# State-space result kept in SBUF, merge on tiles of every 16th token, expert weights handed over in halves

## The diff under test

The state-space result stays in its SBUF tile, which now outlives the phase; the write to DRAM and the 32 reads are gone. A merge tile is therefore every 16th token of half the sequence (tile t: half t % 2, step t // 2). The other mixers' results and x are read with that stride, and the intermediate x and its norm are kept in this order of positions up to the final store, which writes with the stride. Five small constants of the merge are loaded during the state space. In the expert phase a weight matrix is waited for, and given back, by halves; the two output halves of the down product now advance together.

```diff
+strided = lambda dram, j, l: dram.rearrange("(t p l) d -> t l p d", t=CT, l=L)[j, bass.ds(l, 1)]\
+    .rearrange("a p d -> (a p) d")
...
 # state_space, SyncE
+            for name, tile in merge_consts:
+                sp.dma_start(tile[:], io[name]).then_inc(merge_in, 16)
+            sp.wait_ge(merge_in, 16 * len(merge_consts))
             for e in range(2):
                 bank[e][0].wait_free(sp, QUADS, 0)
-            for t in range(CT):
-                sp.dma_start(y_v[t], y[:, t]).then_inc(y_out, 16)
-            sp.wait_ge(y_out, 16 * CT)
...
 # merge_and_route
-        yb = [sb(f"m_y{j}", [P, GW]) for j in range(2)]
+        yb = lambda j, l: y[:, j:j + 1, bass.ds(l, 1), :].rearrange("p t l w -> p (t l w)")
...
-                sp.dma_start(mix[j][:, 0:3 * GW], at(mix_t, t)).then_inc(mix_in[j], 16)
+                sp.dma_start(mix[j][:, 0:3 * GW], strided(mix_dram, j, l)).then_inc(mix_in[j], 16)
...
-                sp.dma_start(xb[j][:], at(x_t, t)).then_inc(x_in[j], 16)
+                sp.dma_start(xb[j][:], strided(io["x"], j, l)).then_inc(x_in[j], 16)
...
-                load_y(0, 0)
-                load_y(1, 1)
-                for dst, src in SMALL:
-                    sp.dma_start(dst[:], src).then_inc(small_in, 16)
...
 # run_experts, SyncE: final store
-                sp.dma_start(tile_of(out_t, t), fin[n]).then_inc(fin_out[n], 16)
+                sp.dma_start(strided(out_dram, n % 2, l), fin[n]).then_inc(fin_out[n], 16)
...
 # run_experts, VectorE
-                        dve.wait_ge(blocks_through[which], end)
                         for half in range(2):
+                            dve.wait_ge((half_through, blocks_through)[half][which], end)
...
 # run_experts, ScalarE, evac_y
                 bank[DOWN + n].wait_full(act, s, 0)
+                if n == 0:
+                    bank[DOWN + 1].wait_full(act, s, 0)
+                    act.sem_inc(blocks_through[2], 1)
...
                 if n == 1:
-                    act.sem_inc(blocks_through[2], 1)
...
 # run_experts, TensorE
-                pe.wait_ge(w_split, expert * 6 + (2 * which + 2 + RAW))
+                pe.wait_ge(w_split, expert * 6 + (2 * which + 1 + RAW))
                 bank[which].wait_free(pe, s, 0)
...
+                for k in range(KD):
+                    if k == KD // 2:
+                        ins.then_inc(half_through[which], 1)
+                        pe.wait_ge(w_split, expert * 6 + (2 * which + 2 + RAW))
+                    ins = product(b[which], xT_hi[j], xT_lo[j],
...
+                                  k, KD - 1)
+                ins.then_inc(bank[which].full, 1)
...
-                pe.wait_ge(w_split, expert * 6 + (6 + RAW))
+                pe.wait_ge(w_split, expert * 6 + (5 + RAW))
                 pe.wait_ge(hT_lo_ready, s + 1)
                 for n in range(2):
-                    down(s, n, at)
+                    bank[DOWN + n].wait_free(pe, s, 0)
+                for k in range(KF):
+                    if k == KF // 2:
+                        ins.then_inc(half_through[2], 1)
+                        pe.wait_ge(w_split, expert * 6 + (6 + RAW))
+                    for n in range(2):
+                        ins = product(b[DOWN + n], hT_hi, hT_lo,
...
+                                      .rearrange("p a f -> p (a f)"), k, KF - 1)
+                        if k == KF - 1:
+                            ins.then_inc(bank[DOWN + n].full, 1)
```

More of the change, by code:

```diff
@@ L972, in _, with state_space @@
             run_slots(pe, slot, prologue)
+strided = lambda dram, j, l: dram.rearrange("(t p l) d -> t l p d", t=CT, l=L)[j, bass.ds(l, 1)]\
+    .rearrange("a p d -> (a p) d")
 out_factor = lambda k: (1.0, 0.5, 0.5, 0.25)[k // 2]
-def state_space(nc, io, u_dram, y_dram, w_out_hi, w_out_lo, s5):
+def state_space(nc, io, u_dram, u, w_out_hi, w_out_lo, s5, merge_consts, merge_in):
     semaphores = []
@@ L1015, in state_space @@
         oo = [sb(f"oo{j}", [P, QUAD, L, GH]) for j in range(2)]
-        u = sb("u_sb", [P, CT, L, GW])
         y = u
@@ L1041, in state_space @@
         u_in, later_in = sem("s_u_in"), sem("s_later_in")
-        y_out = sem("s_y_out")
         pads_set = sem("pads_set")
@@ L1058, in state_space @@
         u_v = u_dram.rearrange("(t c l) w -> t c l w", c=P, l=L)
-        y_v = y_dram.rearrange("(t c l) w -> t c l w", c=P, l=L)
         QUADS = G // QUAD
@@ L1361, in _, with merge_and_route @@
                     quad(2 * i + j, j)
-def merge_and_route(nc, io, mix_dram, y_dram, x2_dram, xn_dram, logits, w_hi, w_lo, route, plan_consts):
+def merge_and_route(nc, io, mix_dram, y, x2_dram, xn_dram, logits, w_hi, w_lo, route, plan_consts, merge_consts):
     semaphores = []
@@ L1380, in merge_and_route @@
         R = NG + NE
[L1381 to L1385, removed]
+        ident, glu_w, glu_b, w_r, b_r = (dict(merge_consts)[n] for n in ("ident", "glu_w", "glu_b", "w_r", "b_r"))
         g_ffn = sb("m_g_ffn", [P, D])
@@ L1406, in merge_and_route @@
         MIXT, PROD, GLU, LOGIT, XNT = 0, 2, 4, 5, 6
-        small_in, late_in = sem("m_small_in"), sem("m_late_in")
+        gain_in = sem("m_gain_in")
         half_set = sem("m_half_set")
@@ L1411, in merge_and_route @@
         mix_in = [sem(f"m_mix_in{j}") for j in range(2)]
-        y_in = [sem(f"m_y_in{j}") for j in range(2)]
         x2_out = [sem(f"m_x2_out{j}") for j in range(2)]
@@ L1425, in merge_and_route @@
         plan_in, choice = sem("m_plan_in"), sem("m_choice")
-        SMALL = [(ident, io["ident"]), (glu_w, io["glu_w"]), (glu_b, io["glu_b"])]
-        LATE = [(w_r, io["w_r"]), (b_r, io["b_r"]), (g_ffn, io["g_ffn"])]
         tiled = lambda dram: dram.rearrange("(t p) d -> t p d", p=P)
-        x_t, mix_t, y_t, x2_t, xn_t = map(tiled, (io["x"], mix_dram, y_dram, x2_dram[0:SEQ, :], xn_dram))
+        x2_t, xn_t = map(tiled, (x2_dram[0:SEQ, :], xn_dram))
         at = lambda dram, t: dram[bass.ds(t, 1)].rearrange("a p d -> (a p) d")
@@ L1452, in _, with load_mix @@
         def _(sp):
[L1453 to L1457, removed]
+            def load_mix(t, j, l):
                 if not (fixed(t) and t < 2):
@@ L1460, in load_mix, with load_x @@
                         bank[MIXT + k].wait_full(sp, t - 2, 0)
-                sp.dma_start(mix[j][:, 0:3 * GW], at(mix_t, t)).then_inc(mix_in[j], 16)
-            def load_x(t, j):
+                sp.dma_start(mix[j][:, 0:3 * GW], strided(mix_dram, j, l)).then_inc(mix_in[j], 16)
+            def load_x(t, j, l):
                 sp.wait_ge(x2_ready, t + 1)
-                sp.dma_start(xb[j][:], at(x_t, t)).then_inc(x_in[j], 16)
+                sp.dma_start(xb[j][:], strided(io["x"], j, l)).then_inc(x_in[j], 16)
             def prologue():
-                load_y(0, 0)
-                load_y(1, 1)
-                for dst, src in SMALL:
-                    sp.dma_start(dst[:], src).then_inc(small_in, 16)
[L1472 to L1477, removed]
+                load_mix(0, 0, 0)
+                load_mix(1, 1, 0)
+                load_x(0, 0, 0)
+                sp.dma_start(g_ffn[:], io["g_ffn"]).then_inc(gain_in, 16)
                 for name, tile in plan_consts:
@@ L1481, in slot @@
             def slot(t, j, i):
-                if not fixed(t) or t + 3 < TILES:
-                    load_y(t + 3, 1 - j)
                 if has(t + 2):
-                    load_mix(t + 2, j)
+                    load_mix(t + 2, j, i + 1)
                 if has(t + 1):
-                    load_x(t + 1, 1 - j)
+                    load_x(t + 1, 1 - j, i + j)
                 sp.wait_ge(x2_ready, t + 3)
@@ L1525, in square_y @@
             def square_y(t, j, i):
-                act.wait_ge(y_in[j], (i + 1) * 16)
                 if not (fixed(t) and t == 0):
                     act.wait_ge(yin_ready, t)
-                nc.scalar.activation(ysq[:], yb[j][:], ACT.Square, scale=GELU_A ** 0.5).then_inc(ysq_ready, 1)
+                nc.scalar.activation(ysq[:], yb(j, i), ACT.Square, scale=GELU_A ** 0.5).then_inc(ysq_ready, 1)
             def gelu(t):
@@ L1591, in _, with gelu_arg, gelu @@
                 dve.sem_inc(k.free, 1)
-            def gelu_arg(t, j):
+            def gelu_arg(t, j, l):
                 dve.wait_ge(ysq_ready, t + 1)
-                V.scalar_tensor_tensor(yin[:], ysq[:], 1.0, yb[j][:], ALU.add, ALU.mult).then_inc(yin_ready, 1)
-            def gelu(t, j):
+                V.scalar_tensor_tensor(yin[:], ysq[:], 1.0, yb(j, l), ALU.add, ALU.mult).then_inc(yin_ready, 1)
+            def gelu(t, j, l):
                 dve.wait_ge(yth_ready, t + 1)
-                V.scalar_tensor_tensor(gy[j][:], yth[:], 1.0, yb[j][:], ALU.add, ALU.mult).then_inc(gy_ready, 1)
+                V.scalar_tensor_tensor(gy[j][:], yth[:], 1.0, yb(j, l), ALU.add, ALU.mult).then_inc(gy_ready, 1)
             def gate_arg(t):
@@ L1671, in slot @@
                 if has(t + 2):
-                    gelu_arg(t + 2, j)
+                    gelu_arg(t + 2, j, i + 1)
                 if has(t + 1):
```

(55 more changed lines are left out.)

## What the kernel has to compute

```python
y_b = s5_mixer(su, ...)                 # state space, then gelu and a gated linear unit
mix = jnp.concatenate([y_a, y_b, y_c, y_d], axis=-1)
x = x + mix @ w_out[l]
h = rmsnorm(x, norm_ffn_g[l])
x = x + hier_moe(h, ...)                # top-1 group, then top-2 experts in it
return rmsnorm(x, norm_final_g)

def s5_mixer(u, ...):                   # the tail of it
    y = jax.nn.gelu(y.reshape(bsz, seq, GROUP_W))
    return y * jax.nn.sigmoid(y @ glu_w + glu_b)

def hier_moe(h, ...):                   # tokens sorted by expert, padded to blocks of 128
    def run_block(args):
        tb, wb, e = args
        xb = x_ext[tb]
        y = (jax.nn.silu(xb @ w_gate[e]) * (xb @ w_up[e])) @ w_down[e]
        return y * wb[:, None]
```

## Where the time went without the edit

| what | us |
|---|---|
| median of 3 runs | 3790.3 (3786.88 to 3790.46) |
| the profiled execution, its own time | 3791.52 |
| its span in the trace | 3789.6 |
| PE busy | 3584.0 (95%) |
| DVE busy | 2243.6 (59%) |
| POOL busy | 1442.8 (38%) |
| ACT busy | 1357.0 (36%) |

### Its profile

How to read it: one execution, slowest core, us unless ns; L and a number is a source line. 1 busy time by engine, 2 the same in 40 slices (tenths; PEclk the granted TensorE clock), 3 DMA queues, 4 the chain that set the end, 5 groups by cost and what they waited for, 6 DMA issues and landing times. The chain is left out here.

```text
span 3789.6 us, 65496 instructions
## 1 busy us (share of the span) xinstructions
PE 3584.0 (95%) x18643; PEld 2980.5 (79%) x18644; DVE 2243.6 (59%) x4791; ACT 1357.0 (36%) x3097; POOL 1442.8 (38%) x1159
## 2 busy tenths in 40 slices
PE   7999999999996979999968999999999999999998
PEld 6888888888885867888856878887888887888886
DVE  5666666666677755666678455553445476552773
ACT  5544544544443532222222323232233333233332
POOL 1222222222221000000006666665666667665554
PEclk9999999999997889999968999999999999999999
DMA  4110110110101033333317566664657677564664
GB/s 132 34 33 22 33 33 22 33 33 22 33 28 69 23 111 132 126 130 127 131 73 245 177 199 188 189 198 131 193 156 213 182 218 226 172 194 112 208 190 115
DMA packets 176321, 463.10 MB, mean 122 GB/s; under 512 B 18624, under 2 KB 30976, under 8 KB 175744
## 3 DMA queue, kind: packets, MB, share of 16 engines
q1 hardware_dynamic: 145872, 362.84, 28.2%
q0 software_dynamic: 30400, 99.68, 11.1%
HBM read 341.32 MB, written 121.67 MB: 122 GB/s over the span
## 5 line engine op out<-in xcount | busy, mean ns | idle before, releaser
L2173 DVE CAST w_hi<-w_raw 128x2048 fp32r<-128x2048 f32 x192 | 303.5, 1581 | 653.3 <-ACTq L2321 342.5
L2377 PE MATMUL e_bank<-w_hi,e_xT_hi 128*128 x1520 | 615.1, 405 | 39.5 <-DVE w_lo L2175 21.2
L2378 PE MATMUL e_bank<-w_lo,e_xT_hi 128*128 x1520 | 603.3, 397 | 0.0
L2379 PE MATMUL e_bank<-w_hi,e_xT_lo 128*128 x1520 | 603.2, 397 | 0.0
L2175 DVE TENSOR_TENSOR w_lo<-w_raw,w_hi 128x2048 fp32r<-128x2048 f32 x192 | 506.1, 2636 | 6.6
L848 PE MATMUL a_bank<-a_w_hi,a_xT_hi 128*128 128x512 f32 (+1 forms) x1280 | 493.8, 386 | 14.5 <-DVE a_xT_lo L604 10.9
L850 PE MATMUL a_bank<-a_w_hi,a_xT_lo 128*128 128x512 f32 (+1 forms) x1280 | 477.7, 373 | 0.0
L849 PE MATMUL a_bank<-a_w_lo,a_xT_hi 128*128 128x512 f32 (+1 forms) x1280 | 477.1, 373 | 0.0
L2377 PEld LDWEIGHTS e_bank<-w_hi,e_xT_hi 128*128 128x128 f32 x1520 | 288.6, 190 | 115.9 <-issue 53.0
L2237 POOL DMA_INDIRECT x_dram<-ys,icol x95 | 245.8, 2587 | 266.5 <-ACTq L2324 251.4
L2379 PEld LDWEIGHTS e_bank<-w_hi,e_xT_lo 128*128 128x128 f32 x1520 | 288.2, 190 | 68.4
(11 more groups left out here) (415 smaller groups left out, 6649.6 us busy)
## 6 DMA issues: line engine op xcount, KB each, us to landing
w_raw<-in_w_gate SPq DMA_DIRECT2D x64, 1024.0 KB, 5.4
w_raw<-in_w_up SPq DMA_DIRECT2D x64, 1024.0 KB, 6.2
w_raw<-in_w_down SPq DMA_DIRECT2D x64, 1024.0 KB, 5.5
a_x<-in_x SPq DMA_DIRECT2D x32, 512.0 KB
m_x<-in_x SPq DMA_DIRECT2D x32, 512.0 KB, 4.6
x_dram<-m_x SPq DMA_DIRECT2D x32, 512.0 KB, 2.6
xn_dram<-m_xn SPq DMA_DIRECT2D x32, 512.0 KB, 2.9
w_raw<-x_dram SPq DMA_DIRECT2D x32, 512.0 KB, 5.6
```

The source lines that it names most:

```text
L2173: V.tensor_copy(w_hi[:, part, :], raw[r][:]).then_inc(w_hi_ready, 1)
L2377: nc.tensor.matmul(out[:], lhs_hi[:, k, :], hi, start=k == 0, stop=False)
L2378: nc.tensor.matmul(out[:], lhs_hi[:, k, :], lo, start=False, stop=False)
L2379: ins = nc.tensor.matmul(out[:], lhs_lo[:, k, :], hi, start=False, stop=k == blocks - 1)
```

## A guess before measuring

The prediction took TensorE, busy 95% of the span, to bound the kernel. It summed 13 us from the passage to the merge and 15 us from the waits for split weights to 28 us: 3762 us, range 3750 to 3776.

## Measured

The changed kernel takes 3746.1 us (median of 4 runs, 3743.06 to 3749.01) against 3790.4 us before (median of 4, 3786.88 to 3790.89).

A forecast was written before the change was run, and what follows sets the result against it.

The forecast's parts named there:

- two gains: Two places where TensorE stands still: passage from state space to merge, 13 us saved; three waits for split weights, 15 us.
- passage to the merge: From state space to merge: without the DRAM write and read only the barrier is left, constants load earlier; 13 us saved.
- forecast 28: Sum of savings over the whole kernel, 28 us, giving 3762 us; faster was given a chance of 0.88.
- waits for split weights: Expert phase: TensorE's three waits, 21.2 us, shrink as weights are refilled and started on by halves; 15 us saved.
- One to two microseconds were allowed for the barrier: Passage from state space to merge: what remains once the DRAM write and read are gone, one to two us.
- lower clock behind a wait: Expert phase: first matmuls after a weight wait ran about 0.43 us apart, so a shorter wait also costs less clock.
- one or two microseconds left of each wait: Expert phase, second weight wait of 7.35 us: refill about 2.8 us and start about 3.5 us earlier leave one or two.
- Everything else is off the path or stays: Rest of kernel, no gain: merge TensorE busy 482 of 487 us, strided loads issued ahead, final store beside last empty blocks.
- The feared way to a slower end: Merge: strided loads make each of 32 tiles wait some 2 us, 64 us lost, about 3826 us; slower given 0.05.

The follow-up runs named there:

- merge part alone: The changed kernel with the expert phase's handing over of weights put back to whole matrices: 3780.6 us, ratio 0.9970 (0.9958 to 0.9981) to the kernel before.

## Afterwards

### Why the prediction missed: right on two gains, blind to a third

The change made the kernel 44.3 us faster (3790.4 to 3746.1 us, ratio 0.9885, interval 0.9868 to 0.9902). The main cause is the handing over and back of expert weights by halves: alone, on the kernel before, it saved 28.0 us, and the traces show the expert phase 29.0 us shorter (1781.3 to 1752.3). The state-space result that stays in SBUF saved the rest: alone, with the new order of rows that comes with it, it gave 11.0 us, and the traces show 14.0 us in the passage to the merge. The forecast was 3762 us, with a range from 3750 to 3776, and the time fell below it. Of the 15 us or so that the two gains brought beyond the forecast 28, about 10 came from waits that the prediction did not look at, 3 from the waits for split weights and 1 from the passage.

- **The passage to the merge, 13 us forecast: right.** The write to DRAM and the read back stood in the way of everything behind them, and without them the first projection product came 14.0 us sooner (30.3 to 16.3 us behind the start of the last result's eviction); 13.3 of these lie ahead of the first merge tile. One to two microseconds were allowed for the barrier, and 1.15 are left between the last eviction and that tile. The constants, which are now loaded earlier, were not tried alone; before, TensorE began about 0.5 us after its first operand of the merge was done, waiting for them.
- **The waits for split weights, 15 us forecast: right in kind, a little too small.** They fell from 21.2 us to 6.6, which is 14.6 us of idling, and the three blocks of the expert phase with such a wait got 18.1 us shorter (77.6 to 59.5). The forecast named the lower clock behind a wait, but one or two microseconds left of each wait makes 15 to 18 us from the idling alone, so the 15 held nothing for it. Both halves of the idea work. With the giving back by halves kept and the handing over put back to whole matrices these waits were 17.3 us; with the handing over kept and the giving back put back they were 11.4 us. The lower clock was real: around the wait of 7.35 us it stood at the lower of its two levels for 10.2 us, and the first matmuls behind the wait started 0.43 us apart; around the 1.18 us that are left it stayed at the upper level, and they start 0.23 us apart. The first of the three waits went only from 6.46 to 3.31 us, and the matmuls behind it still start 0.43 us apart.
- **"Everything else is off the path or stays": wrong.** This is the step that failed: it put at nothing what the change does to every other wait of the expert phase. It passed over the largest entry of TensorE's wait list in the expert phase, 22.6 us in 29 waits that the profile could put down to no releaser. Two of these are the phase's start and end; the other 27, 12.5 us in all, stood ahead of gate products while VectorE was refilling the weight ring. TensorE waited there for GpSimd's split of the next x, the last link of a chain of GpSimd's steps that took about 10 us beside VectorE's splitting and 5.7 us in a quiet block. The refill half a product earlier moved VectorE's splitting against that chain, and 9 such waits, 8.0 us, were left. This brought about 10 us (9.8 by the lengths of the blocks with such a wait).
- **That this is the cause was shown twice.** With the earlier refill alone taken out of the changed kernel, the waits were back (29, 14.7 us) and the expert phase took 20.9 us more, 8.1 of them in the blocks with the longer weight waits. And with nothing changed in the kernel before but GpSimd's order, the split of x ahead of the copy and the gather, all 27 were gone and the time fell by 13.3 us (ratio 0.9959, interval 0.9944 to 0.9974). A short wait costs more than its idle time, too: those blocks took 18.69 to 18.88 us from transposes to transposes where blocks without a wait took 18.04 to 18.11, for 0.35 to 0.57 us of idling. Why it costs more is not shown.
- **The feared way to a slower end did not come about.** Reading rows 64 KB apart might have made TensorE wait at each of the 32 tiles of the merge. The strided loads of x landed in 4.8 us (4.6 before), and merge and plan took 581.1 us (581.5 before).
- **6.3 us of the two profiled executions are no effect of the change.** The state space took 162.7 us before and 156.4 in the changed kernel; but with the merge part alone, the very same state space, it took 161.5, and in two other kernels with that code 156.5 and 167.7. What differs is how long the clock stands at the lower of its two levels: its first few microseconds apart, 6.8 us in the traces of 156.4 and 156.5, 17.0 in that of 161.5, 20.4 in that of 162.7 and 30.7 in that of 167.7. The two gains, 14.0 and 29.0 us, make 43.0 of the 44.3 us measured between the medians without it.

The Trainium skill, "SBUF — State Buffer", section "Who interferes with whom", states that VectorE and GpSimd share a pair of ports as an exclusive lock, and that a VectorE instruction with two inputs in SBUF contends for it with a GpSimd instruction that reads SBUF: whichever issues first holds it for its whole instruction and the other blocks. The traces agree: GpSimd's split of h, begun 0.50 us into a 2.29 us operation of VectorE with two inputs in SBUF, took 2.94 us instead of 1.29, which is about the rest of VectorE's operation and then its own time; where GpSimd was first, VectorE's operation took 3.33 us instead of 2.29.

The 9 short waits that are left in the changed kernel, five of them longer (1.13 to 1.19 us), are the same kind of wait: the chain took 9.82 to 10.53 us in those blocks, and at most 9.27 in all others. What stays open is how to keep VectorE's refill off the chain in these blocks too; no run here tries it. The two parts alone add to 39.0 us where both together gave 44.3; the intervals are wide enough for that, and the stage lengths show no interplay.

### What to carry to other kernels

A wait that the profile can't put down to anyone is still a wait: add such entries up, see what they have in common (here that all stood ahead of a gate product while VectorE was refilling weights), and look at every operand of the waiting instruction before calling the rest "off the path". When a producer on VectorE is made to run earlier, ask which GpSimd work it will now meet or leave alone, since that alone was worth about 10 us of the 44 here. And within a chain on a busy helper engine, do first what the critical engine needs next: exchanging two steps on GpSimd removed all 27 short waits and bought 13.3 us, where the earlier refill left 9 of them.

### What the runs showed of the hardware

The same GpSimd operation took 1.29 us in a quiet block and 2.94 us beside VectorE's splitting, and a copy of 3 integers a partition 0.18 and 1.18 us, in one trace.

TensorE's granted clock fell to the lower level in the state space in some executions and not in others, in a stretch where TensorE was busy 38.75 of 40 us (clock 0.87) against 38.65 of 40 (clock 1.00) in another kernel with the same work there. In the 10 us ahead of the place where it fell or did not, TensorE was busy 9.06 us in both. Over five traces (the kernel before, the changed kernel, the merge part alone, and the changed kernel with either half of the handing over put back) the state space took 156.4 to 167.7 us with the same work, so that a difference of a few microseconds between two profiled executions there need not come from a change.
